# The middle phase of a two-layer encoder trunk on one core, rewritten

**Profiler page.** One profiled execution on the slowest core, in us unless ns is written; L12 is line 12 of the kernel. 1 busy time (PEld: TensorE's weight loads), 2 busy tenths in 40 slices (PEclk: granted clock), 3 DMA queues, 4 the chain that ended last, 5 costly groups with the idle time before them and its releaser, 6 DMA issues.

```text
span 2327.8 us, 30508 instructions
## 1 busy us (share of the span) xinstructions
PE 2062.0 (89%) x9456; PEld 1666.9 (72%) x9456; DVE 1726.1 (74%) x1573; ACT 1273.3 (55%) x1200; POOL 299.5 (13%) x288
## 2 busy tenths in 40 slices
PE   4889999995899999999994987777589999999993
PEld 2768686865688888888873774555578888888882
DVE  4758686866688888888886435545668888888884
ACT  1231313233577777777774325344367777777772
POOL 1000000002211212211110000000212112111110
PEclk8899999996899999999996987787699999999997
DMA  7645565655799999999983210102399999999992
GB/s 280 223 151 195 176 207 174 203 173 165 293 362 374 373 384 394 363 381 375 371 327 138 82 72 19 64 18 75 113 358 372 375 383 362 383 393 378 376 355 111
DMA packets 148061, 603.62 MB, mean 259 GB/s; under 512 B 23819, under 2 KB 32075, under 8 KB 94128
## 3 DMA queue, kind: packets, MB, share of 16 engines
q1 hardware_dynamic: 128368, 560.00, 63.9%
q0 software_dynamic: 19648, 43.07, 5.3%
HBM read 592.13 MB, written 30.99 MB: 268 GB/s over the span
## 4 chain that ended last, share of the span: by engine, by line
PE 77%; DVE 10%; issue 5%; DMA 4%; ACT 3%; POOL 1%; DVEq 0%; ACTq 0%; POOLq 0%; SPq 0%
PE acc L279 17%; PE acc L281 17%; PE acc L280 17%; PE aux L279 6%; PE aux L280 5%; PE aux L281 5%; DVE scratch L391 2%; PE aux L1544 2%; PE aux L600 1%; PE aux L621 1%; PE acc L881 1%; ACT w_raw L1440 1%; DVE small L1806 1%; DMA w_raw<-in_ada_w 1%; PE aux L354 1%
## 5 line engine op out<-in xcount | busy, mean ns | idle before, releaser
L274 DVE TENSOR_TENSOR w_lo<-w_raw,w_hi 128x2048 fp32r<-128x2048 f32 x328 | 748.3, 2289 | 105.9 <-ACT w_hi L267 96.3
L267 ACT ACTIVATE w_hi<-w_raw 128x2048 fp32r<-128x2048 f32 x328 | 627.6, 1917 | 362.9 <-PE acc L281 142.8
L279 PE MATMUL acc<-w_hi,act_hi 128*128 128x512 f32 (+1 forms) x2016 | 773.7, 384 | 22.0 <-issue 8.6
L281 PE MATMUL acc<-w_hi,act_lo 128*128 128x512 f32 (+1 forms) x2016 | 764.7, 379 | 0.0
L280 PE MATMUL acc<-w_lo,act_hi 128*128 128x512 f32 (+1 forms) x2016 | 764.0, 379 | 0.0
L279 PEld LDWEIGHTS acc<-w_hi,act_hi 128*128 128x128 f32 x2016 | 385.1, 191 | 108.0 <-issue 31.2
L281 PEld LDWEIGHTS acc<-w_hi,act_lo 128*128 128x128 f32 x2016 | 383.7, 190 | 70.8
L280 PEld LDWEIGHTS acc<-w_lo,act_hi 128*128 128x128 f32 x2016 | 384.4, 191 | 67.1
L274 DVE TENSOR_TENSOR w_lo<-w_raw_more,w_hi 128x2048 fp32r<-128x2048 f32 x140 | 321.0, 2293 | 104.1 <-ACT w_hi L267 104.1
L267 ACT ACTIVATE w_hi<-w_raw_more 128x2048 fp32r<-128x2048 f32 x140 | 268.1, 1915 | 67.8 <-PE acc L281 40.5
L279 PE MATMUL aux<-w_hi,act_hi 128*128 128x512 f32 x560 | 223.0, 398 | 5.6 <-DVE act_lo L733 5.6
(11 more groups left out here) (237 smaller groups left out, 1714.4 us busy)
## 6 DMA issues: line engine op xcount, KB each, us to landing
w_raw<-in_moe_w SPq DMA_DIRECT2D x280, 1024.0 KB, 7.1
w_raw_more<-in_moe_w SPq DMA_DIRECT2D x140, 1024.0 KB, 7.1
w_raw<-in_ada_w SPq DMA_DIRECT2D x48, 1024.0 KB, 5.2
w_raw<-in_ret_w_in SPq DMA_DIRECT2D x24, 1024.0 KB, 5.2
w_raw<-in_kv_ada_w SPq DMA_DIRECT2D x8, 1024.0 KB, 5.2
w_raw<-in_ret_w_out SPq DMA_DIRECT2D x8, 1024.0 KB, 5.1
x_hat<-scratch POOLq DMA_DIRECT2D x16, 512.0 KB, 7.4
w_raw<-in_kv_w SPq DMA_DIRECT2D x8, 1024.0 KB, 6.4
```

Source lines behind the costliest of these rows:

```text
L267: eng.activation(WH[:, wslot, :], raw_slot(rslot), ACT.Copy).then_inc(hi_done, 1)
L274: eng.tensor_tensor(WL[:, wslot, :], raw_slot(rslot), WH[:, wslot, :].bitcast(F32), ALU.subtract).then_inc(raw_used, 1)
L279: nc.tensor.matmul(out_ap, ah, wh, start=first, stop=False)
L281: return nc.tensor.matmul(out_ap, al, wh, start=False, stop=last)
```

**Timings so far.**

| what | before |
|---|---|
| median of 3 runs | 2332.72 us |
| profiled execution, its own time | 2329.43 us |
| its span in the profile | 2327.8 us |
| TensorE busy in matmuls | 2062.0 us (89%) |
| VectorE busy | 1726.1 us (74%) |
| ScalarE busy | 1273.3 us (55%) |
| mean granted TensorE clock | 0.925 |
| middle phase, last step of norm 2 to the last residual add | about 1277 to 1636 us |

**Task.**

```python
def _shared_kv(x, c_act, ada_w, ada_b, norm_g, w_kv, k_norm):
    shift, scale = jnp.split(c_act @ ada_w + ada_b, 2, axis=-1)
    h = _modulate(_rmsnorm(x, norm_g), shift, scale)
    kv = h @ w_kv
    k = _rmsnorm(kv[..., :DIFF_QK].reshape(bsz, seq, DIFF_HEADS, 2, DIFF_HEAD_DIM), k_norm)
    v = kv[..., DIFF_QK:].reshape(bsz, seq, DIFF_HEADS, 2 * DIFF_HEAD_DIM)
    return k, v

# layer 1: h = _modulate(_rmsnorm(x, norm_mix[1]), sh1, sc1)
def _diff_attention(h, k, v, w_q, q_norm, lam, subln, w_out, lambda_init):
    q = _rmsnorm((h @ w_q).reshape(bsz, seq, DIFF_HEADS, 2, DIFF_HEAD_DIM), q_norm) * (DIFF_HEAD_DIM ** -0.5)
    def block(args):                                   # one block of 128 queries
        s = jnp.einsum('bqhtd,bkhtd->bhtqk', qi, k)
        p = jax.nn.softmax(jnp.where(mask, s, -jnp.inf), axis=-1)
        a = p[:, :, 0] - lam_full * p[:, :, 1]
        return jnp.einsum('bhqk,bkhv->bqhv', a, v)
    ...
    o = _rmsnorm(o, subln) * (1.0 - lambda_init)       # 8 heads of 128 values
    return o.reshape(bsz, seq, DIFF_V) @ w_out
# x = x + g1 * y; then norm, routing to 2 of 16 experts, experts, x = x + g2 * moe
```

**Patch.** The middle phase keeps the same products. Norm 3 is taken within the first key projection, into buffers of its own. The order of projections becomes key, key, query, query, value; the transposes of each key or query norm stand inside the projection that follows. The two groups form one run of 32 units. Between units TensorE computes the second value half (4 parts of 24 matmuls, after units 1, 4, 7 and 10), the transposes of group 0's output (after 19 to 22) and group 0's output projection (8 parts of 12 matmuls, after 23 to 30). All of these use one PSUM bank, and the transposed weights of a unit have one bank where they had two. GpSimd's copies of the keys are gone. Weights of this phase use two raw and two split slots in place of three and four. In the routing, the slot table and the fill of its list are issued after the rows are put, and no longer ahead of the router's weights.

```diff
-KV_SLOT = [0, 1, 2, 0, 1, 2, 0, 1, 0, 1]
-HALF_SLOT = [0, 1, 2, 0]
-SLOT_BACK = [1, 2, 4, 3]
+MID_RING, MID_OUT1 = 2, 14
...
-            return dict(HR=sc(8192, 2048), S=RAW[:, 3, 0:1024], B=RAW[:, 3, 1024:2048], G=sc(8192, 1024))
+            return dict(HR=sc(8192, 2048), S=RAW[:, 2, 0:1024], B=RAW[:, 2, 1024:2048], G=sc(8192, 1024))
...
+        AH3 = WH[:, 2:4, :].rearrange("p a (k t) -> p (a k) t", t=T)
+        AL3 = WL[:, 2:4, :].rearrange("p a (k t) -> p (a k) t", t=T)
+        def norm_dst(n):
+            return (AH3, AL3) if n == 3 else (AH, AL)
...
+        def mid_w(m):
+            if m < MID_OUT1:
+                return WH[:, m % MID_RING, :], WL[:, m % MID_RING, :]
+            at = (m - MID_OUT1) * 2048
+            return flat(AH)[:, at:at + 2048], flat(AL)[:, at:at + 2048]
+        def mid_ready(eng, n0, m):
+            eng.wait_ge(raw_arrived[m % MID_RING], 16 * (n0 * (MOE_CHUNKS // MOE_RING) + (C_MOE0 // RING + m // MID_RING + 1)))
             s0 = moe_s(1, n0) - MIX_CHUNKS
-            split_lo(dve, KV_SLOT[m], m % RING, n0 * 2 + (C_MOE0 // RING + KV_SLOT[:m + 1].count(KV_SLOT[m])), free_steps(s0 + m), s0 + m + 1)
+            if m < MID_RING:
+                eng.wait_ge(pe_steps, free_steps(s0 + m))
+            elif m < 12:
+                eng.wait_ge(pe_steps, fin(s0 + (m - MID_RING)))
+            else:
+                eng.wait_ge(fill_ps, 4)
+        def mid_hi(act, n0, m):
+            mid_ready(act, n0, m)
+            act.activation(mid_w(m)[0], RAW[:, m % MID_RING, :], ACT.Copy).then_inc(hi_done, 1)
+        def mid_lo(dve, n0, m):
+            mid_ready(dve, n0, m)
+            dve.wait_ge(hi_done, moe_s(1, n0) + (m + 1 - MIX_CHUNKS))
+            hi, lo = mid_w(m)
+            dve.tensor_tensor(lo, RAW[:, m % MID_RING, :], hi.bitcast(F32), ALU.subtract).then_inc(raw_used, 1)
...
-            if layer == 0:
-                hold(pool, y_store, 32)
-            hold(pool, slots_in, 16 * (layer + 1))
+            hold(pool, id_put, 144 * layer + 16)
...
+        QT = [sc(8192, 2048).rearrange("p (h t) -> p h t", h=4), RAW[:, 2, :].rearrange("p (h t) -> p h t", h=4)]
         JUNK = PT[:, 0, :]
-        OUT = RAW[:, 2, :].rearrange("p (t j v) -> p t j v", t=TT, v=P)
-        ON = RAW[:, 3, 1024:2048].rearrange("p (b j v) -> p b j v", b=2, v=P)
+        OUT = [SPARE_H[:, g * 2048:(g + 1) * 2048].rearrange("p (t j v) -> p t j v", t=TT, v=P) for g in range(2)]
+        ON = SPARE_L[:, 1024:2048].rearrange("p (b j v) -> p b j v", b=2, v=P)
+        GATE2, TMP2 = SPARE_L[:, 2048:3072], SPARE_L[:, 3072:4096].rearrange("p (b n) -> p b n", b=2)
...
+        def qk_T_pe(pe, z, t):
+            if z == 0 and t == 0:
+                pe.wait_ge(n_lo, TT * 4)
+            if z or t >= 2:
+                pe.wait_ge(a_kv, z * 4 + (t - 1))
+            pe.wait_ge(acc_free, (20 + z) * 4 + (4 + t + 1))
+            for j in range(4):
+                last = nc.tensor.transpose(AUX[:, t % 2, j * P:(j + 1) * P], KN[:, t % 2, j * P:(j + 1) * P], ident)
+            last.then_inc(a_T, 1)
+        def mid_project(pe, c0, m, w, A_hi, A_lo, before, between):
+            for q in range(2):
+                pe.wait_ge(raw_used, c0 + (m + q + 5))
+                wh, wl = mid_w(m + q)
+                for t in range(TT):
+                    if q == 0:
+                        before(t)
+                        pe.wait_ge(acc_free, w * 4 + (t + 1))
+                    for k in range(4):
+                        last = mm3(ACC[:, t, :], A_hi[:, 4 * q + k, t * P:(t + 1) * P], A_lo[:, 4 * q + k, t * P:(t + 1) * P],
+                                   wh[:, k * 512:(k + 1) * 512], wl[:, k * 512:(k + 1) * 512],
+                                   first=(k == 0 and q == 0), last=(k == 3 and q == 1))
+                    last.then_inc(pe_steps, 1)
+                    between(q, t)
+        def out_part(out_ap, m, t):
+            wh, wl = mid_w(m)
+            for k in range(4):
+                lhs = slice(k * T + t * P, k * T + (t + 1) * P)
+                last = mm3(out_ap, BH[:, lhs], BL[:, lhs], wh[:, k * 512:(k + 1) * 512], wl[:, k * 512:(k + 1) * 512],
+                           first=(k == 0), last=(k == 3))
+            return last
         UNITS = [(j, qb) for j in range(4) for qb in range(TT)]
-        def mix_pos(g, i):
-            arrived = {0: g * 2 + 4, 1: g + 4, 2: g + 3, 3: g * 2 + 5}[i]
-            return HALF_SLOT[i], arrived
+        N_UNITS = 2 * len(UNITS)
+        def unit(U):
+            j, qb = UNITS[U % 16]
+            return U // 16, j, qb, (qb + 1) * P
+        V_AT = {1: 0, 4: 1, 7: 2, 10: 3}
+        V_OUT_AT = {u + 2: t for u, t in V_AT.items()}
+        OUT_W_AT = {13: 12, 14: 13, 15: 14, 16: 15}
+        ROOT_AT, NORM_AT, OT_AT, PART_AT = 17, 18, 19, 23
...
             c0 = moe_c(1, n0) - MIX_CHUNKS
             kv = io["kv_w"].rearrange("(o k) n -> o k n", o=1)
-            for m in range(8):
-                u, q = m // 2, m % 2
-                if m == 2:
+            wide = [(kv, 0), (kv, 512), (io["diff_w_q"][0:1], 0), (io["diff_w_q"][0:1], 512), (kv, 1024), (kv, 1536)]
+            for m in range(MIX_CHUNKS):
+                if m == MID_RING:
                     combine_load(sp, 0, n0)
-                    sp.wait_ge(x_done, X_DONE[2] - TT + 3)
-                load_chunk(sp, KV_SLOT[m], k_rows(kv[:, :, u * 512:(u + 1) * 512], 4, q), 4, c0 + (m + 2 if m >= 3 else m - 1 if m < 2 else 4))
-            with sp.Fori(0, 2) as g:
-                for i in range(4):
-                    if i < 2:
-                        src = k_rows(io["diff_w_q"][0:1, :, ds(g * 512, 512)], 4, i)
-                    else:
-                        src = k_rows(io["diff_w_out"][0:1, ds(g * 512, 512), (i - 2) * 512:(i - 1) * 512], 4, 0)
-                    if i == 1:
-                        sp.wait_ge(out_free, g + 1)
-                        sp.sem_inc(sp_held, 1)
-                    load_chunk(sp, mix_pos(g, i)[0], src, 4, g * 4 + c0 + (8 + i + 5 - SLOT_BACK[i]))
+                if m < 12:
+                    w, at_ = wide[m // 2]
+                    src = k_rows(w[:, :, at_:at_ + 512], 4, m % 2)
+                else:
+                    g = (m - 12) // 2
+                    src = k_rows(io["diff_w_out"][0:1, g * 512:(g + 1) * 512, (m % 2) * 512:(m % 2 + 1) * 512], 4, 0)
+                load_chunk(sp, m % MID_RING, src, 4, c0 + (m + 3 if m >= MID_RING else m - 1))
...
             def moe_prelude(n, gate_row):
                 layer = int(n == 4)
                 norm_pool(pool, n)
-                pool.dma_start(SLOTS, io["slots"]).then_inc(slots_in, 16)
-                if layer == 0:
-                    hold(pool, slots_in, 16)
-                    for i in range(2):
-                        pool.dma_start(slot_ids[i].rearrange("(b p) c -> p b c", p=P),
-                                       NO_IDS.rearrange("p (o c) -> p o c", o=1).broadcast_to([P, Y_BLOCKS, ID_ROW])).then_inc(y_store, 16)
                 pool.dma_start(WR[:, :, 0:NG], k_rows(io["moe_w_group"][layer:layer + 1], 8, 0)).then_inc(lg_in, 16)
                 pool.dma_start(WR[:, :, NG:20], k_rows(io["moe_w_expert"][layer:layer + 1], 8, 0)).then_inc(lg_in, 16)
                 pool.dma_start(BR[:, 0:NG], io["moe_b_group"][layer:layer + 1, :].broadcast_to([P, NG])).then_inc(lg_in, 16)
...
             def moe(layer, n0):
                 base = 0 if layer == 0 else n0
                 put_rows(pool, layer)
+                pool.dma_start(SLOTS, io["slots"]).then_inc(slots_in, 16)
+                hold(pool, slots_in, 16 * (layer + 1))
+                pool.dma_start(slot_ids[layer].rearrange("(b p) c -> p b c", p=P),
+                               NO_IDS.rearrange("p (o c) -> p o c", o=1).broadcast_to([P, Y_BLOCKS, ID_ROW])).then_inc(id_put, 16)
                 if layer == 0:
                     hold(pool, lg_ps, TT)
                     norm_pool(pool, 2)
...
             n0 = moe(0, None)
             hold(pool, x_done, X_DONE[2])
             pool.dma_start(LAMV, io["diff_lam"].rearrange("o a d -> o (a d)").broadcast_to([P, 4 * HD])).then_inc(lam_in, 16)
-            hold(pool, a_kv, 8)
             norm_pool(pool, 3)
-            with pool.Fori(0, 2) as g:
-                hold(pool, a_kv, g * 4 + 9)
-                for j in range(4):
-                    if j >= 2:
-                        hold(pool, s_ps, g * 16 + 4 * (j - 1))
-                    pool.tensor_copy(KS[j % 2], KT[:, ds(g * 4 + j, 1), :].rearrange("p o t -> p (o t)")).then_inc(ks_in, 1)
-                hold(pool, s_o, g * 16 + 16)
-                pool.dma_start(GATE2, rows2[10:11, :].broadcast_to([P, D])).then_inc(gate_in, 16)
+            hold(pool, a_kv, 4 * TT)
...
+            norm_act_hi(act, 3, [0, 1])
+            for z in range(4):
+                mid_hi(act, n0, 2 * z + 2)
+                def after(t):
+                    if z == 0 and t >= 2:
+                        pass
+                    if z == 0 and t <= 2:
```

(220 more changed lines are left out.)

291 lines of the change are left out of this document (73 added, 218 removed).

**Effect.** The edit saved 2.7% of the run time.

| what | before | after |
|---|---|---|
| median | 2333.64 us (4 runs) | 2267.53 us (4 runs, 2264.38 to 2272.88) |
| ratio, 95% interval | | 0.973 (0.9712 to 0.9748) |
| span of the profiled execution | 2327.8 us | 2270.8 us |
| mean granted TensorE clock | 0.925 | 0.94 |
| TensorE busy in matmuls | 2062.0 us | 2046.3 us |

A forecast was written before the change was run, and what follows sets the result against it. The prediction held that hand-overs between engines, not TensorE's own work, bound the changed phase. Savings of 7 + 18 + 12 + 3 + 3 + 8 = 51 us, less 6 for ring stalls, gave 2288 us, likely 2266 to 2306.

The forecast's parts named there:

- the units are a loop of three engines: Attention units: about 3.3 us each, no engine above 70% busy, a loop between TensorE, VectorE and ScalarE.
- fillers in them: Units: 41 us of chunks moved in cost 38, with 9 for splits, norms and adds; fillers alone save 3 us.
- the seam between the groups closes: Between the groups: group 0's 12 us tail falls away, a 13 us query gap is covered, 41 us move into units.
- a query projection with its norm has some 13 us of gap: Query projections: 37.2 us against 20.5 for two chunks, some 13 us of gap, twice, covered by the next projection; saves 18.
- 5 were forecast (13 less 8): Before the units: 13 us of query gap covered, but for about 8 us between last value projection and units.
- the router's bias load frees 8 us: Layer 0 routing: first product waits 7.8 us for its bias load; issuing it ahead of the slot table saves about 8.
- norm 3 saves 7 us of its 14.1: Norm 3: exposed for 14.1 us; its transposes stay, about 7 us, so 7 are saved.
- 6 us go to stalls on the two-slot weight ring: Weight ring: each split waits for the chunk two before; 6 us taken off the gain.
- 3 us come from a clock that stays up: TensorE clock in the middle phase: some 3 us saved because it stays up.
- 28 for the unit stretch: Units and seam: 41 us moved in at a cost of 38, 13 us query gap covered, 12 us tail gone.
- The strongest way to the other side: Units: fillers cost their doubled length (80 us for 41), ring stalls each projection 4 us; near 2345 us; chance slower 0.02.

**Why the prediction was right in direction and too small.**

The main cause of the measured gain is that hand-overs between engines, which lay open while TensorE waited and its clock fell, are now covered by the next projection or the next unit. Put back one at a time they cost: norm 3 (the norm of layer 1's input) as a block between projections 15.8 us, the transposes of the key and query norms ahead of the next projection 28.1 us, the end of the first group of 16 attention units as a block between the groups 22.7 us, and the old order of the routing loads in layer 0 7.2 us. They sum to 73.8 us and not to the gain, since not each of them is the form that the kernel before had: at each key norm it left TensorE idle for 2.6 us, where the transposes put ahead leave 5.9. The account by stages does give the gain: 21.2 us in the projections, 33.2 from the first to the last unit, 7.2 in the routing of layer 0, minus 0.9 at the end of the phase, 60.7 us. The profiled spans differ by 57.0, with 3.6 us lost ahead of anything that changed, and the ratio 0.973 says 63 us (59 to 67).

The measured 2267.53 us is within the forecast range of 2266 to 2306, but near its end: the prediction had the mechanism, and mis-sized terms of its sum.

Point by point:

- That the units are a loop of three engines and that fillers in them (matmuls of other products put between units) are not free: right. The prediction had 41 us of work cost 29 us in longer units, and 9 more for splits, norms and adds. Measured were 16.8 us for the value parts (14 forecast), 10.2 for the output parts (15) and 7.6 for the rest (9), 34.6 against 38. With 35.4 us of filling matmuls left out, the stretch of units got 23.1 us shorter, so each microsecond of them costs 0.65. With the value parts ahead of the units the phase was 7.9 us longer, 4.8 of that for a weight split that then lay open. The Trainium skill, "Perfetto Trace Analysis", section "Optimization Strategy", advises interleaving regimes whose busiest engine differs. This trace agrees in direction: the units had TensorE busy 36.65 of 52.70 us, and the interleaving as such was worth about a third of the work put in.
- That the seam between the groups closes, with its query norm, its tail and its output projection: right. It went from 72.6 to 4.9 us, 67.7 less; the forecast has 66 for it (41 + 13 + 12). The end of the first group put back as a block takes 22.7 of the 33.2 us that this stage gained. Of those 22.7, 13.7 are the open chain with its slow clock; the rest is that the 21.8 us of output projection and its norm cost 12.8 between the units. The other 10.5 us are what the second query projection moved ahead and the value parts moved in give together, and no run separates them.
- That a query projection with its norm has some 13 us of gap: the prediction compared 37.2 us with 20.5, which is 16.7, and does not say where the rest went. It also took a chunk of 48 matmuls for 10.3 us from a stretch in which 24 of the 234 matmuls were short transposes; these matmuls start 0.227 us apart, so a chunk takes 10.9 and two take 21.8. From the end of the fourth projection to the first unit's mixing, the stage gained 7.3 us where 5 were forecast (13 less 8).
- That the router's bias load frees 8 us: right. From the last residual add to the router's first product it was 17.5 us before and 10.3 after, and 17.5 again with the old order put back. In layer 1, where the prediction counts nothing, nothing moved: from the last residual add to the end it was 691.1 us before and 691.7 after.
- That norm 3 saves 7 us of its 14.1: this is one of the two terms furthest off. The whole 14.1 us went. In the kernel before, the first four projections with their two key norms took 101.6 us from first matmul to norm 3; in the kernel after, four projections take 101.8 us with norm 3's transposes in them. The prediction charged 7 us for these transposes, but they take 0.9 to 1.1 us for each of the four tiles, 3.7 in all, and the closed key norms pay for them: between the last matmul of one projection and the first of the next, 4.7 and 4.9 us passed in the kernel before, with TensorE idle for 2.6 of them each time. The prediction did not count these among the gaps, since it named only those of the two query norms.
- That 6 us go to stalls on the two-slot weight ring in the projections: this is the other, and nothing showed in its place. TensorE never waited for a split there, and only 1.4 us in all for a bank. A projection takes 24.3 us, a split about 4.2 (1.9 on ScalarE, 2.3 on VectorE), and it stands inside the norm's work in the shadow of the next chunk. Such a split did show where no chunk covers it: at the entry to the units, where the forecast had 8 us and 5.6 passed from the last projection to the first full maxima.
- That 3 us come from a clock that stays up: right in direction, and too small. The granted clock over the projections rose from 0.90 to 0.98. TensorE was busy for 125.00 us in place of 130.42, with 16 matmuls more, so at least 5.4 of the 21.2 us are faster matmuls, and the other 15.8 are less idle time. The runs with a hand-over opened again agree: over the same 594 matmuls the clock was 0.92 and the busy time 5.0 us longer with norm 3 as a block, 0.91 and 6.1 us longer with the transposes ahead. These busy times rest on modelled ends of matmuls.

So of the 45 us forecast, 28 for the unit stretch became 33.2, 8 for the routing 7.2, and 9 for the projections (7 + 5 + 3 - 6) became 21.2: 13.9 for norm 3 and the key norms, 7.3 for the rest, with the clock's share in both and no stall. That the time still fell within the range is owed to its width. The strongest way to the other side, fillers at their whole doubled length, did not occur: they cost less than their length at full clock. The 2345 us given for it leave out the 9 us for splits, norms and adds that the prediction charges elsewhere; with them it is some 2353.

**What to carry to other kernels.**

When a phase is a row of products with a norm or a softmax between them, list every place where TensorE stands until another engine is done, not only the longest. Here one of 5.9 us that recurs four times cost 28.1 us, and a single block of 14.1 us in the kernel before cost 15.8 when it was put back. Moving the dependent transposes behind the first tiles of the next product closed the four. Count the clock with the wait: 5 to 6 us of each of these costs were slower matmuls. Work put between the steps of a loop that waits on other engines is not free: here it cost 0.65 us for each microsecond, so close the open hand-overs first. When two traces are compared, measure from the last common event, not from the start.

**What the runs showed of the hardware.**

- With matmuls of other products between the units, these ran at a granted clock of 0.87, with most of these matmuls left out at 0.76, and the first group of the kernel before had 0.76. The loop's own transposes of the mixed weights were busy for 321 ns each in the first case and 353 ns in the second.
- After TensorE had waited 4.0, 1.6 and 2.8 us within norm 3 in the kernel before, some 12 matmuls at the start of the first query projection start 0.43 us apart and the next ones 0.23 us. With norm 3 put back as a block and with the first group's end put back as a block, it is again 12 matmuls at 0.43 us behind the open hand-over.
- The square root in the first group's norm now falls between the exponentials of two units, which costs ScalarE two loads of its tables in the midst of them; in its timeline in the kernel after:

```profile
1477.47 1.28 ACT L1524 ACT_TABLE_LOAD   x1
1478.77 0.31 ACT L1524 ACTIVATE small<-small 128x16 f32<-128x16 f32 x1
1479.09 1.28 ACT L1498 ACT_TABLE_LOAD   x1
```

  The Trainium skill, "ScalarE: Activation LUTs", section "What ACT_TABLE_LOAD costs", gives about 1283 ns for such a load; the trace agrees, with 1.28 us. The same section adds about 1380 ns of drain to every switch; here nothing of it shows, as the square root starts 0.02 us after its load has ended and the load 0.09 us after the work before it.
